# Order of masks, copies and weighted products in a banded attention stage

### Which function is being tuned?

```python
# 16 query heads, 2 key/value heads, head width 64, window 128 keys, one sink logit per head
q, k, v = split(x @ w_in + b_in)           # rope on a quarter of q and k
scores = einsum("bnqkgd,bnskd->bnqkgs", qb, kb) * dh ** -0.5
scores = where(visible, scores, NEG_INF)   # blocks of 128 queries see their own and the previous key block
m = max(scores); p = exp(scores - m); l = sum(p)
m_all = max(m, sink); rescale = exp(m - m_all)
out = (p @ v) * (rescale / (l * rescale + exp(sink - m_all)))
return out @ w_out
```

### What was edited?

On VectorE both heads of a pair are masked in a row, and then both heads of the pair before are copied; the first `rows_out` stands behind the second mask, and the two parts of `normed(0)` follow the copies of pairs 6 and 7. The turning of the result follows all copies. On TensorE the weighted values of a head are computed one pair later than before, and the first part of the turning of the result follows the last turned probabilities.

```diff
 # TensorE
                     g = 2 * pair - 2
+                    if g:
+                        weighted(g - 2)
                     turn_probs(g)
                     if g:
                         weighted(g - 1)
-                    if pair == NH // 2:
-                        pe.wait_ge(xg_ready, 4 * OUT_INPUTS.index(ti + 1) + 2)
-                        turn_x(ti + 1, 0)
                     turn_probs(g + 1)
-                    weighted(g)
-                    if pair == NH // 2:
-                        turn_x(ti + 1, 1)
+                pe.wait_ge(xg_ready, 4 * OUT_INPUTS.index(ti + 1) + 2)
+                turn_x(ti + 1, 0)
+                weighted(NH - 2)
                 weighted(NH - 1)
+                turn_x(ti + 1, 1)
                 out_proj(n, 5)
 # VectorE
                 masked(0)
+                masked(1)
                 rows_out(2, lambda t: Q2BANK[t], 512, 512, base + 5, (0,))
-                masked(1)
-                for step in range(2, NH + 2):
-                    if step < NH:
-                        masked(step)
-                    if step == 2:
+                for pair in range(1, NH // 2 + 1):
+                    if pair < NH // 2:
+                        masked(2 * pair)
+                        masked(2 * pair + 1)
+                    if pair == 1:
                         rows_out(2, lambda t: Q2BANK[t], 512, 512, base + 5, (1,))
-                    g = step - 2
-                    if g >= 0:
+                    for g in (2 * pair - 2, 2 * pair - 1):
                         dve.wait_ge(pT_ps, g + 1)
                         dve.tensor_copy(pT[:, g % 2, :], PS[:, 2 + g % 2, 0:384]).then_inc(pT_done, 1)
-                    if step == GQ + 4:
-                        normed(0, (0,))
-                    if step == GQ + 6:
-                        normed(0, (1,))
-                    if step == NH:
-                        turned(TBASE[n] + 1, 0)
+                    if pair in (6, 7):
+                        normed(0, (pair - 6,))
+                turned(TBASE[n] + 1, 0)
                 turned(TBASE[n] + 1, 1)
                 normed(1)
```

### What does the profiler show before the change?

The page is one execution under the profiler, slowest core; times in us unless marked ns, Lnnn a source line. Parts: engine busy times, 40 slices in busy tenths (PEclk is TensorE's granted clock), DMA queues, the critical chain, the costliest instruction groups (busy, mean ns, idle before and its releaser), DMA issues.

```text
span 1027.9 us, 14582 instructions
## 1 busy us (share of the span) xinstructions
PE 1002.3 (98%) x5268; PEld 828.2 (81%) x5268; DVE 604.5 (59%) x740; ACT 506.7 (49%) x709; POOL 122.8 (12%) x240
## 2 busy tenths in 40 slices
PE   7999999998999999999999999999999999999997
PEld 5888888777878888887888888778887878888885
DVE  5645545667574545547645455678795675454554
ACT  6444443556474344446443444568774465434342
POOL 4700000051000000001000000007271210000000
PEclk9999999999999999999999999999999999999999
DMA  9665655550346555654755656364243137555551
GB/s 331 231 195 175 202 175 193 164 198 29 114 158 214 190 191 177 203 172 145 237 181 186 194 175 202 126 216 146 70 164 113 53 125 244 175 193 184 183 163 42
DMA packets 123817, 175.45 MB, mean 171 GB/s; under 512 B 7233, under 2 KB 98562, under 8 KB 123778
## 3 DMA queue, kind: packets, MB, share of 16 engines
q1 hardware_dynamic: 121824, 171.00, 50.4%
q0 software_dynamic: 864, 3.15, 0.9%
q10 hardware_dynamic: 1090, 0.77, 0.3%
HBM read 173.85 MB, written 1.05 MB: 170 GB/s over the span
## 4 chain that ended last, share of the span: by engine, by line
PE 89%; DVE 7%; ACT 2%; issue 1%; DMA 0%; ACTq 0%; DVEq 0%; POOLq 0%; POOL 0%
PE banks L1079 18%; PE banks L1081 18%; PE banks L1080 18%; PE banks L1117 9%; PE banks L1119 9%; PE banks L1124 9%; PE banks L1395 2%; PE banks L1153 2%; DVE xT_low L1707 2%; DVE w_low L1688 1%; DVE mixer_arena L1939 1%; ACT xT_high L709 1%; PE banks L1097 1%; DVE mixer_arena L1838 0%; PE banks L1294 0%
## 5 line engine op out<-in xcount | busy, mean ns | idle before, releaser
L1688 DVE TENSOR_TENSOR w_low<-w_raw,w_high 128x2048 fp32r<-128x2048 f32 x153 | 352.7, 2307 | 215.2 <-ACT w_high L687 187.7
L1079 PE MATMUL banks<-w_high,xT_high 128*128 128x512 f32 (+1 forms) x880 | 350.2, 398 | 7.6 <-DVE xT_low L1707 7.1
L1081 PE MATMUL banks<-w_high,xT_low 128*128 128x512 f32 (+1 forms) x880 | 342.6, 389 | 0.5 <-issue 0.5
L1080 PE MATMUL banks<-w_low,xT_high 128*128 128x512 f32 (+1 forms) x880 | 341.8, 388 | 0.0
L687 ACT ACTIVATE w_high<-w_raw 128x2048 fp32r<-128x2048 f32 x108 | 206.4, 1911 | 114.4 <-PE banks L1124 113.7
L1079 PEld LDWEIGHTS banks<-w_high,xT_high 128*128 128x128 f32 x880 | 165.8, 188 | 44.2 <-DVE xT_low L1707 8.4
L1081 PEld LDWEIGHTS banks<-w_high,xT_low 128*128 128x128 f32 x880 | 165.6, 188 | 36.0 <-issue 0.9
L1080 PEld LDWEIGHTS banks<-w_low,xT_high 128*128 128x128 f32 x880 | 166.0, 189 | 31.4
L1117 PE MATMUL banks<-w_high,hT_high 128*128 128x512 f32 x320 | 124.9, 390 | 0.0
L1119 PE MATMUL banks<-w_low,hT_high 128*128 128x512 f32 x320 | 124.5, 389 | 0.0
L1124 PE MATMUL banks<-w_high,hT_low 128*128 128x512 f32 x320 | 98.6, 389 | 0.0
(11 more groups left out here) (251 smaller groups left out, 845.4 us busy)
## 6 DMA issues: line engine op xcount, KB each, us to landing
w_raw<-in_l_ffn_w_in SPq DMA_DIRECT2D x172, 512.0 KB, 4.7
w_raw<-in_l_ffn_w_out SPq DMA_DIRECT2D x88, 512.0 KB, 3.9
w_raw<-in_b_w_in SPq DMA_DIRECT2D x32, 512.0 KB, 4.5
w_raw<-in_a_w_in SPq DMA_DIRECT2D x10, 512.0 KB, 4.5
w_raw<-in_a_w_out SPq DMA_DIRECT2D x8, 512.0 KB, 4.1
w_raw<-in_b_w_out SPq DMA_DIRECT2D x8, 512.0 KB, 3.9
gain_rows<-in_l_norms POOLq DMA_DIRECT2D x6, 512.0 KB, 4.3
w_raw<-in_l_ffn_w_in SPq DMA_DIRECT2D x8, 256.0 KB, 4.5
```

What stands on the lines that cost most here:

```text
L1079: pe.matmul(dst, sh, wh, start=start, stop=False)
L1080: pe.matmul(dst, sh, wl, start=False, stop=False)
L1081: return pe.matmul(dst, sl, wh, start=False, stop=stop)
L1688: dve.tensor_tensor(wlo[:, c % 3, :], raw[:, c % 3, :], whi[:, c % 3, :], ALU.subtract).then_inc(w_lo, 1)
```

### How fast was the old version?

| | |
|---|---|
| time, median of 3 runs | 1030.66 us (1029.91 to 1030.8) |
| profiled execution: its own time | 1029.64 us |
| profiled execution: span | 1027.9 us |
| TensorE matmul busy | 1002.3 us, 98% of the span |
| TensorE weight load busy | 828.2 us, 81% |
| VectorE busy | 604.5 us, 59% |
| ScalarE busy | 506.7 us, 49% |
| GpSimd busy | 122.8 us, 12% |
| chain that ended last | TensorE 89%, VectorE 7%, ScalarE 2%, issue 1% |
| granted TensorE clock | 0.999 of full speed |

### What happened to the run time?

The edit hardly moved the run time (-0.38%).

The changed kernel takes 1028.15 us (median of 17 runs, 1027.22 to 1028.67) against 1031.33 us before (median of 17, 1029.91 to 1041.65). The ratio is 0.9962, with a 95% interval from 0.9947 to 0.9978; the ratio of the two medians is 0.9969. Without these two, the means differ by 3.1 us (1031.28 and 1028.14).

The account below looks back on a forecast made before the run. Waits mostly through TensorE, joined by VectorE at the start, pair 6 and tail, bound the attention stage. Gains 1.3 + 0.6 + 1.1 + 0.1 = 3.1 us, trimmed to 2.9: 1030.7 - 2.9 = 1027.8 us, 8 in 10 between 1026.8 and 1029.7.

Parts of the forecast that it names:

- The start: First pairs: row write and copy moved behind the masks start scores earlier; about 1.9 us, of which 1.3 remain at the fourth.
- Steady pairs: Even-head weighted product, one pair behind, finds its values ready: 0.3 us for each of two pairs, 0.6 us gained.
- Pair 6: Both masks precede the copies and the normalisation, so its 3.89 us shrinks towards 2.8: 1.1 us gained.
- The tail: Delayed products cover the turned rows' round trip, but turning starts only after all probabilities are turned: about 0.1 us net gain.
- After the stage: From the output projection on, TensorE is 98% busy and weights are ahead, so nearly all of 3.1 us stays.
- The strongest way to the other side: Late copies stall TensorE each pair, normalisations delay the last copies: 0.3 us for eight pairs, 1033 us; slower by over 0.2%: 0.05.

### Why was the prediction right, and where its steps were off?

The prediction was 1027.8 us, 2.9 us off the first time of before (1030.66 us). Measured were 1028.15 us, 3.2 us below the kernel before by the medians (1031.33 us), or 3.1 us without its two longest executions. It had the sign, the size and the stage right. The trace gives 2.83 us from the first score product to the output projection, where the steps summed to 3.1 us. That the sum came so close is in part luck: the start was put 0.45 us too low, and the steady pairs, pair 6 and the tail 0.39, 0.16 and 0.17 us too high, so that the errors largely cancelled. Below, pairs and heads are counted from 0, and mask 14 is VectorE's mask of the first head of the last pair.

**Main cause.** Two changes of order make up the gain only together: VectorE masks both heads of a pair before it copies turned probabilities, and TensorE multiplies the even head of each pair with the values just behind the next scores instead of just ahead of them (the odd head's product stays where it was). With VectorE's new order alone the kernel took 1033.42 us, and with TensorE's new order alone 1039.43 us, against 1030.76 us before on that chip; with both, the stage is 2.83 us shorter. Two masks in a row let the next scores start early, but they push the copies back. With TensorE's old order a weighted product waits for such a copy and holds up the next scores: with VectorE's half alone the product of the first pair waited 1.82 us, scores 2 came 6.91 us after the first scores (6.89 before, 5.06 with both), and a pair took 3.74 us instead of 3.06. Behind the next scores the product finds its copy done, and so the early masks are worth something. With TensorE's half alone VectorE's second mask stands behind a late copy, and each pair took 3.49 us even at full clock. The prediction reckoned the terms one by one, which gave about the right sum, since it reckoned them on the whole change; it did not say that none of them but the first 0.66 us is to be had from one half.

**The start** (predicted 1.9 us at pair 2, 1.8 at pair 3, 1.3 at pair 4): measured 1.83, 1.77 and 1.75 us. The first two hold. The row write between the first two masks carries 0.66 us of it: moved alone it shortened the stage by 0.65 us. The third was mis-sized. The step was that the scores of pair 4 wait for ScalarE's last copy of the turned queries, and they do (the copies end at 242.27 us, the scores start at 242.35 us); but the copies came as much earlier as all else did, so nothing was given back there.

**Steady pairs** (predicted 0.3 us a pair, 0.6 us in all): measured 0.10 us a pair, 0.21 us from pair 4 to pair 6. The mechanism was right and the size was off. The even head's product did wait for its copy: it opened with 0.33 us, where the same product in pair 3, with its copy done 0.19 us ahead, opened with 0.17 us. But such a wait is worth only the excess, 0.16 us, and the prediction took 0.3 us, about the whole opening. The start-up loss behind the scores, which the prediction called similar, grew a little on top: the turning that stood there lost about 0.15 us by it (0.48 against 0.33 us), and the product that stands there now loses 0.19 us (0.36 against 0.17 us) with its copy long done. Why a piece right behind the scores opens slowly was not tried.

**Pair 6** (predicted 1.1 us): from 3.89 us to 2.95 us, 0.94 us. The size is near, but the reading behind it holds only in part. With the normalisation put between the masks of pair 6 again, the pair took 3.43 us, so the normalisation explains 0.48 us of its 0.94. And this does not carry to the end: the scores of pair 7 then came 0.48 us later and the output projection at the same time (28.70 us after the first scores, 28.75 with the plain change), as VectorE reaches mask 14 at the same time either way. Counted at VectorE's masks, 1.97 us were gained at mask 12, 2.36 us at mask 14 and 2.83 us at the output projection. Between the two masks a wait went: before, TensorE waited 0.77 us for mask 13 and VectorE then 0.60 us for the scores of pair 7, and with the change VectorE goes straight on.

**The tail** (predicted 0.1 us gained): from the scores of pair 7 to the output projection it took 7.85 us before and 7.92 us after, 0.07 us lost. TensorE waits 0.40 us for the copy of head 12, which stands behind the normalisation and two masks. Counted from mask 14 the tail got shorter, 6.92 us before and 6.45 us after. Before, the second half of the normalisation (0.68 us) stood between the last two masks, and now it stands behind a copy; that this is the cause was not tried alone.

**After the stage** (predicted: nearly all stays): it stayed as far as the run of small matmuls in the DeltaNet stage, where one gap that the profile puts down to nothing was 0.22 us before and 0.92 us after. The same gap was 0.56, 0.52 and 0.20 us with VectorE's half alone, with the row write moved and with the normalisation between the masks. It doesn't follow the attention stage, and its cause was not tried. By this gap and by the later start of the stage, the two profiles differ by only 1.4 us of span where the medians differ by 3.2 us; the profiled execution of before (1029.64 us) was also shorter than all 17 timed ones.

**The strongest way to the other side** in the prediction, late copies that stall TensorE in each pair and end at 1033 us, did not happen with the whole change. It is just what happened when TensorE's half was left out: 1033.42 us.

### What carries over to other kernels?

When two in-order engines hand work back and forth, an order that lets one run ahead pays only if the other no longer stands on the late result: reckon such changes as a pair, and expect each half alone to lose (here 2.7 and 8.7 us) where both together gain 3. Price a wait by its excess over the same instruction without one (here 0.16 us, not 0.33), and ask whether what moves into the place of another takes over a loss that belongs to the place. A shorter iteration counts only if the engine that limits the tail also gets there earlier: compare the start of that engine's next piece, not the length of the iteration.

### What did the runs show of the hardware?

TensorE's granted clock fell to half (1.2 GHz) within the stage in both profiles of TensorE's half alone, each time within 1.5 us after a wait of 1.91 or about 1.35 us with sparse work around it (in the second profile TensorE was busy for 0.74 of the last 2 us before the first fall), and it came back after about 7 and 10 us. The two levels match the Trainium skill, page "TensorE: Matmul & The Clock Gate", section "What's actually happening": the clock has a slow level for an idle array and a fast one for a busy array, 1.2 and 2.4 GHz. But the length of the wait alone did not decide here. With VectorE's half alone TensorE waited 1.82 us at nearly the same place, longer than the 1.35 us, and its windows read (us from:to, length, busy us and count, granted clock as a share of 2.4 GHz, DMA share, GB/s):

```profile
234.00:236.00 2.00, 0.86 (x8) 1.00 0.08 28
236.00:238.00 2.00, 1.32 (x12) 1.00 0.00 0
238.00:240.00 2.00, 1.85 (x16) 1.00 0.00 0
```

The clock stayed at full, and what made the difference was not tried. Where the clock fell, it cost far more than the waits: the stage took 41.6 us with TensorE's half alone against 31.6 us before, while at full clock its pairs were only 0.43 us longer each. The kernel before has rare executions of 1041 to 1042 us too; two of them on the shared chip had a mean granted clock of 0.987 and 0.986 instead of 0.999. Where in the kernel their clock fell was not seen. Whether the change makes them rarer (two of 17 before, none of 17 after) is open: with the normalisation between the masks, and all else of the change in place, one execution of ten took 1039.11 us at a mean granted clock of 0.987.
